# Attention layers: where the logits and the pool mixing stand between the gate blocks

### What is the reference?

```python
for l in range(DEPTH):                       # DEPTH = 2
    h = rms_norm(x, norm_g[l])
    proj = h @ w_in[l]                       # pool, heads, index, memory and 3 * 1024 gate columns
    y_pool = multi_scale_pool(pool_u, pool_w[l], pool_scale[l]) * silu(pool_z)
    # 8 heads of 64: logits, top-k mask, bias, softmax, values
    y_attn = dsa_attention(aq, ak, av, iq, ik, iw, rel_bias) * silu(az)
    # 4 heads of 128 over 256 memory rows: logits, softmax, values
    y_mem = memory_attention(mq, mk, mv) * silu(mz)
    g = sigmoid(gates)
    merged = g0 * (y_pool @ w_branch[l, 0]) + g1 * (y_attn @ w_branch[l, 1]) + g2 * (y_mem @ w_branch[l, 2])
    x = x + merged @ w_out[l]
```

### What does the change do?

The loop over the gate blocks issues two things at other places. The logits of the next group stand behind the transposes, ahead of the fourth block, instead of behind the fourth block. The pool mixing stands behind the values after the first block, instead of behind the second block. All waits inside these functions stay, and no other engine's program changes.

```diff
                         if s == 0 and i:
                             values(i - 1)
-                        if s == 1 and i in (2, 3):
-                            pool_mix(i - 2)
+                            if i in (2, 3):
+                                pool_mix(i - 2)
                         if s == 2:
                             transposes(i)
-                    if i < 5:
-                        logits(i + 1)
+                            if i < 5:
+                                logits(i + 1)
```

### What does the profiler show before the change?

The page is one execution under the profiler, slowest core; times in us unless marked ns, Lnnn a source line. Parts: engine busy times, 40 slices in busy tenths (PEclk is TensorE's granted clock), DMA queues, the critical chain, the costliest instruction groups (busy, mean ns, idle before and its releaser), DMA issues.

```text
span 1217.0 us, 26120 instructions
## 1 busy us (share of the span) xinstructions
PE 1173.9 (96%) x10852; PEld 1137.1 (93%) x10852; DVE 850.7 (70%) x1345; ACT 619.0 (51%) x1012; POOL 223.2 (18%) x250
## 2 busy tenths in 40 slices
PE   6999999999999999999998789999999999999997
PEld 6999999999999999999898689999999999999997
DVE  4855857667968566578698667686876687866554
ACT  6645455544645555536567633333333646644453
POOL 3100150002100520022002014372641051000001
PEclk9999999999999999999999889999999999999999
DMA  8654655444755654456555232323323666566654
GB/s 297 211 175 146 196 167 165 139 146 153 250 156 175 196 160 143 135 161 181 200 143 163 85 104 74 120 75 91 111 75 124 211 207 189 188 199 189 212 191 148
DMA packets 59941, 196.29 MB, mean 161 GB/s; under 512 B 6414, under 2 KB 14120, under 8 KB 59696
## 3 DMA queue, kind: packets, MB, share of 16 engines
q1 hardware_dynamic: 51136, 182.71, 48.5%
q10 hardware_dynamic: 8160, 9.53, 2.4%
q0 software_dynamic: 528, 2.40, 0.8%
HBM read 190.37 MB, written 4.23 MB: 160 GB/s over the span
## 4 chain that ended last, share of the span: by engine, by line
PE 86%; DVE 5%; ACT 2%; issue 2%; DVEq 2%; DMA 1%; POOLq 1%; ACTq 0%
PE stream_ps L316 19%; PE stream_ps L317 18%; PE stream_ps L331 14%; PE stream_ps L310 4%; PE stream_ps L311 3%; PE stream_ps L312 3%; PE free_ps L2310 2%; PE stream_ps L2091 2%; PE free_ps L2322 2%; PE stream_ps L2404 2%; DVE w_lo L302 1%; PE stream_ps L367 1%; PE stream_ps L372 1%; PE stream_ps L368 1%; DVE qkvT L1480 1%
## 5 line engine op out<-in xcount | busy, mean ns | idle before, releaser
L302 DVE TENSOR_TENSOR w_lo<-raw,w_hi 128x1024 fp32r<-128x1024 f32 x342 | 427.8, 1261 | 186.9 <-ACT w_hi L296 185.8
L296 ACT ACTIVATE w_hi<-raw 128x1024 fp32r<-128x1024 f32 x342 | 356.2, 1052 | 63.9 <-PE stream_ps L2091 26.0
L316 PE MATMUL stream_ps<-h_hi,w_hi 128*128 128x256 f32 x1248 | 300.2, 282 | 2.2 <-DVE h_lo L1809 0.9
L317 PE MATMUL stream_ps<-h_lo,w_hi 128*128 128x256 f32 x1248 | 294.0, 277 | 0.0
L316 PEld LDWEIGHTS stream_ps<-h_hi,w_hi 128*128 128x128 f32 x1248 | 234.7, 188 | 7.7 <-issue 4.0
L317 PEld LDWEIGHTS stream_ps<-h_lo,w_hi 128*128 128x128 f32 x1248 | 234.8, 188 | 0.4
L331 PE MATMUL stream_ps<-h_hi,w_lo 128*128 128x256 f32 x1200 | 161.8, 277 | 0.0
L331 PEld LDWEIGHTS stream_ps<-h_hi,w_lo 128*128 128x128 f32 x1200 | 148.4, 188 | 0.0
L310 PE MATMUL stream_ps<-h_tiles,w_hi 128*128 128x256 f32 (+1 forms) x384 | 117.8, 307 | 9.4 <-DVE w_lo L302 5.8
L311 PE MATMUL stream_ps<-h_tiles,w_hi 128*128 128x256 f32 (+1 forms) x384 | 110.2, 287 | 0.0
L312 PE MATMUL stream_ps<-h_tiles,w_lo 128*128 128x256 f32 (+1 forms) x384 | 110.0, 286 | 0.0
(11 more groups left out here) (451 smaller groups left out, 2395.5 us busy)
## 6 DMA issues: line engine op xcount, KB each, us to landing
raw<-stream_dram SPq DMA_DIRECT2D x342, 512.0 KB, 4.0
gate_spill<-gate_out ACTq DMA_DIRECT2D x16, 128.0 KB, 2.5
decay<-gate_spill POOLq DMA_DIRECT2D x2, 640.0 KB, 12.2
xT<-xT_dram SPq DMA_DIRECT2D x4, 272.0 KB, 5.5
wik<-wik_dram ACTq DMA_DIRECT2D x2, 544.0 KB, 6.1
mem_raw<-memT_dram SPq DMA_DIRECT2D x2, 512.0 KB, 5.8
hankel<-rel_scratch POOLq DMA_DIRECT2D x1, 1024.0 KB, 8.5
x_spill<-xT ACTq DMA_DIRECT2D x1, 1024.0 KB, 11.7
```

The costliest lines, as they stand in the source:

```text
L296: nc.scalar.activation(w_hi[s][:, :, :], raw[:, s, :].rearrange("p (k n) -> p k n", k=KT), ACT.Copy).then_inc(hi_ready, 1)
L302: nc.vector.tensor_tensor(w_lo[s][:, :, :], raw[:, s, :].rearrange("p (k n) -> p k n", k=KT), w_hi[s][:, :, :].bitcast(F32), ALU.subtract) ...
L316: nc.tensor.matmul(ps, l_hi, r_hi, start=first, stop=False)
L317: nc.tensor.matmul(ps, l_hi, r_lo, start=False, stop=False)
```

### How long did it take before?

| | before |
|---|---|
| time, median of 3 | 1216.22 us |
| profiled execution: time, span | 1218.95 us, 1217.0 us |
| TensorE matmul busy | 1173.9 us, 96% |
| VectorE busy | 850.7 us, 70% |
| ScalarE busy | 619.0 us, 51% |
| GpSimd busy | 223.2 us, 18% |
| chain that ended last: TensorE, VectorE, ScalarE | 86%, 5%, 2% |

### What was predicted before the run?

TensorE, 96% busy, was taken to bound the kernel where the change acts. New waits of 9.8 us less 2.5 us of saved switches gave +7 us, hence 1223 us, between 1217.5 and 1228.

### What happened to the run time?

The edit cost 0.69% of the run time.

The changed kernel takes 1224.95 us, the median of 15 runs, against 1216.28 us for the kernel before beside it: ratio 1.0069, 95% interval 1.0051 to 1.0088, so 0.69% slower, some 8.4 us. One of the 15 runs, at a granted clock of 0.85 where the others had 0.99, took 1302.54 us, and the ratio leaves it out.

What follows compares the result with a forecast made beforehand.

Steps and rivals of the forecast that it cites:

- the mechanism: Between block four and the next block: without the logits' 0.86 us pause, the ScalarE and VectorE chain ends 0.86 us later.
- No one waited for the logits: At the logits: no engine is listed as waiting for them, so having them earlier saves no wait.
- Wait of the pool mixing for the maximum: Pool mixing, now right behind the values: stalls about 0.9 us for the maximum, four times, 3.6 us.
- Logits that wait for the mixing's buffer: Logits behind the transposes: need the mixing's buffer free again, about 0.3 us, four times, 1.2 us.
- Transposes of the second pair: Transposes of the second pair, which waited already: 0.85 us more in each layer, 1.7 us.
- Memory heads: Memory heads, pause 1.9 us against slack 1.25 us: 0.65 us, about 1 us in the next group, 3.3 us over two layers.
- Saved switches: TensorE, between weight stream and small products: 14 fewer changes over both layers, 0.1 to 0.25 us each, some 2.5 us saved.
- The strongest way to the other side: Gate blocks: slack catches up the later chain, only saved switches remain, 1212.5 us; faster by over 0.3% had chance 0.08.

### Why was the prediction right, and which terms were mis-sized?

The prediction was 1223 us, slower by 7 us; measured were 1224.95 us and a ratio of 1.0069 (8.4 us). The direction and the mechanism held: the logits had been a pause in which the other engines caught up. Several terms of the sum were mis-sized, and that the sum came out close is in part luck, as their errors went opposite ways.

**Main cause.** In the kernel before, the logits of the next heads (0.86 us of TensorE, 1.9 us for memory heads) stood between the fourth gate block of a group and the first of the next. In that time ScalarE evacuated the fourth block and split the weights from which VectorE's chain goes on to the scores, the maximum and the normalisation. With the logits ahead of the fourth block this pause is gone; the chain, which begins at that block's end, comes later as seen from TensorE, and TensorE waits for it. The stage, from a layer's first logits to the values of its last memory heads, grew from 181.62 to 190.32 us over both layers, by 8.70 us. With the logits alone moved it grew by 8.35 us, with the pool mixing alone moved by -0.08 us. With the change kept and only ScalarE's split put ahead of its evacuation, the stage was 181.05 us, 9.27 us less than with the change and 0.57 us less than before. With the change kept and the pause refilled by 7.8 us of empty products, the stage grew by only 0.70 us more.

**No one waited for the logits.** This step held: no engine is listed as waiting for them before, and having them 2.7 us earlier ahead of the values in the third group brought nothing forward. VectorE, first in its own order, had a weight split to do that waited for ScalarE. The Trainium skill, "PSUM — Partial Sum Buffer", section "Engine vs sequencer instructions", says that the queues of ScalarE and VectorE are strict first-in first-out; the trace agrees: in the changed kernel ScalarE sat idle for 2.04 us and then evacuated at 199.50 before it split at 199.78, and with its place in the order moved ahead of the evacuation, in another run, the same split had ended at 197.26, before the evacuation at 198.35.

**Wait of the pool mixing for the maximum.** Forecast 0.9 us four times, 3.6 us; the listed waits are 1.0 to 1.2 us each, 4.4 us, and the stretches grew by 4.59 us. The forecast took the pause's 0.86 us and counted the maximum as just in time. In layer 0 the maximum was ready 0.02 us ahead of the end of the values before and 1.05 us behind it after (204.31 against 203.26), so the chain came 1.07 us later and not 0.86.

**Logits that wait for the mixing's buffer.** Forecast 1.2 us; the stretches from the transposes to the next values grew by 1.13 us net. TensorE's list has only one wait of 0.3 us there, so that all of the growth is this wait is not shown.

**Transposes of the second pair.** Forecast 1.7 us, measured 2.20 us; TensorE waited 1.36 us in each layer where it had waited 0.27 us.

**Memory heads: mis-sized.** Forecast 3.3 us, measured 0.98 us. Of the two parts of this term the first held: 0.65 us a layer for the first pair of memory heads, measured 0.49 us. The second failed: about 1 us a layer for the last pair, measured 0.00 us. Before the normalisation (L1315) VectorE makes another low part (L302), and two paths meet there: ScalarE's exponentials and its next split, which follow the maximum, and VectorE's own work on the values, which waits for TensorE. Only lateness beyond the later path counts. The first pair, layer 1, in the changed kernel:

```profile
497.86 1.23 DVE L302 TENSOR_TENSOR w_lo<-raw,w_hi 128x1024 fp32r<-128x1024 f32 x1 [1.62 <-ACT w_hi L296]
...
499.25 1.14 DVE L1315 TENSOR_SCALAR soft<-soft,stat 128x256 f32<-128x256 f32 x4
...
500.45 1.09 PE L2031 MATMUL free_ps<-cst,soft 128*128 128x128 f32 x8
```

Here ScalarE's path is the later one. Counted from the start of the values, the normalisation ends at 7.07 us, where it had ended at 5.39 us before: 1.68 us later. The slack of 1.25 us that had stood between the normalisation and the transposes took most of it, and TensorE paid the rest. The last pair, layer 1, in the kernel before:

```profile
502.70 0.69 DVE L1336 TENSOR_TENSOR mixed<-free_ps,mz 128x512 f32<-128x512 f32 x1 [2.38 <-PE free_ps L2048]
...
504.77 1.23 DVE L302 TENSOR_TENSOR w_lo<-raw,w_hi 128x1024 fp32r<-128x1024 f32 x1
...
506.16 1.15 DVE L1315 TENSOR_SCALAR soft<-soft,stat 128x256 f32<-128x256 f32 x4
...
508.09 1.04 PE L2031 MATMUL free_ps<-cst,soft 128*128 128x128 f32 x8
```

and in the changed kernel:

```profile
510.82 0.69 DVE L1336 TENSOR_TENSOR mixed<-free_ps,mz 128x512 f32<-128x512 f32 x1 [0.65 <-PE free_ps L2048]
...
513.39 1.23 DVE L302 TENSOR_TENSOR w_lo<-raw,w_hi 128x1024 fp32r<-128x1024 f32 x1 [0.59 <-ACT w_hi L296]
...
514.79 1.15 DVE L1315 TENSOR_SCALAR soft<-soft,stat 128x256 f32<-128x256 f32 x4
...
516.21 1.03 PE L2031 MATMUL free_ps<-cst,soft 128*128 128x128 f32 x8
```

Before, VectorE's own path was the later one: it waited 2.38 us for the values (L1336), and ScalarE's split had been done for 1.26 us when L302 began. Counted from the start of the values the maximum came 1.73 us later, and the wait for the values shrank by as much, to 0.65 us. Now L302 waits 0.59 us for ScalarE, and the normalisation ends 0.27 us ahead of the transposes instead of 0.78. That slack took what was left, and TensorE lost nothing. Slack has to be counted where paths meet, and not only at the end.

**Saved switches: mis-sized.** Forecast -2.5 us, at 0.1 to 0.25 us for each of 14 places. In group 0, where nothing waits, logits behind the transposes save 0.13 us in each layer (16.52 to 16.39 us from the first logits to the first values). With the mixings alone moved the stage was 0.08 us shorter, with what they still waited counted in. Ten times 0.13 and 0.08 make some 1.4 us as an estimate. The hole of 0.33 us in the weight loads behind the logits moved with them (it stands at 196.46 us in the changed kernel, layer 0) and was never for the taking.

The wrong sizes worked against each other. The waits of the attention heads and the mixing, 6.5 us by the forecast, came to 7.92 us of growth in their stretches, 1.4 us more. The memory heads lost 2.3 us less than forecast. All else in the stage got shorter by 0.20 us instead of 2.5, 2.3 us less saved, since most of the saved switches lie inside the stretches that now wait and cannot be told apart there. So the stage grew by 8.70 us where the sum gave 7.3. The strongest way to the other side, that slack catches up the late chain, was real only for the memory heads.

### What carries over to other kernels?

Small products that stand between two blocks of a saturated engine can be what pays for the other engines' work at that boundary; before moving them, ask which chain begins at the end of the block in front, and when TensorE next needs its result. If a move on the bound engine is to pay, first bring forward the start of that chain: here the split ahead of the evacuation on ScalarE gave back all of the 8.70 us in the stage, and 0.57 us more; the whole time showed no gain clear of the scatter. A new wait in the list names where lateness is paid, not what caused it: with the mixing put back, 4.4 us of waits for the maximum turned into 4.6 us at the logits.

### What did the runs show of the hardware?

The maximum's last step, a tensor_scalar of 128x4 on VectorE, takes 0.17 us in groups 2 and 3, but 0.67 us in group 0 and 0.72 us in group 1. In both of these it runs beside GpSimd, in group 1 beside GpSimd's adding of masks. VectorE's timeline in the changed kernel, layer 0, groups 0 and 1:

```profile
174.79 0.67 DVE L1354 TENSOR_SCALAR stat<-stat 128x4 f32<-128x4 f32 x1
...
188.47 0.72 DVE L1354 TENSOR_SCALAR stat<-stat 128x4 f32<-128x4 f32 x1
```

GpSimd's in the same execution:

```profile
174.69 0.74 POOL L526 TENSOR_TENSOR pu<-sum_b,pu 128x256 f32<-128x256 f32 x1
...
188.00 1.17 POOL L500 TENSOR_TENSOR masked<-bias,mask 128x512 f32<-128x512 f32 x1
```

The pairs end at 175.46 and 175.43, and at 189.19 and 189.17. In the kernel before the pair of group 1 ended at 188.81 and 188.79. These 0.55 us stand in the chain to the transposes of group 1, which waited 0.27 us in each layer even before the change. The Trainium skill, "SBUF — State Buffer", section "Who interferes with whom", says that tensor_scalar can, under conditions that it names, take the pair of ports that VectorE shares with GpSimd, and that whoever comes second is blocked until the first is done; the trace agrees, as VectorE began second both times and the ends are 0.02 and 0.03 us apart. No run took the masks away.

The program behind the stage is the same in all these kernels, but from the last values to the end of the span it took 1220.6 - 522.74 = 697.9 us in the profiled execution of the changed kernel and 1220.7 - 516.15 = 704.6 us in that with the mixing alone moved, at a granted clock of 0.99 in both. A single whole time could hardly have told 8 us from nothing here; the stage times of two layers agree within 0.2 us.
